# Two token halves through each stage end of a hybrid encoder step

**Profiler page.** How to read it: one execution, slowest core, us unless ns; L and a number is a source line. 1 busy time by engine, 2 the same in 40 slices (tenths; PEclk the granted TensorE clock), 3 DMA queues, 4 the chain that set the end, 5 groups by cost and what they waited for, 6 DMA issues and landing times.

```text
span 2729.5 us, 47230 instructions
## 1 busy us (share of the span) xinstructions
PE 2577.2 (94%) x17816; PEld 2418.3 (89%) x17816; DVE 1718.3 (63%) x3029; ACT 1183.7 (43%) x2273; POOL 359.2 (13%) x406
## 2 busy tenths in 40 slices
PE   6999999999888899999989999999987898999998
PEld 6999998998557799999979999987875697999997
DVE  6667676112656866666786666663855578666666
ACT  5444443323542444444464444433255526444453
POOL 4000000433411200000010000012246321000000
PEclk8999999999999899999989999998999998999998
DMA  3323322243394132123212222222130621222221
GB/s 105 109 93 113 109 68 66 65 116 112 103 321 140 54 93 93 63 71 99 79 47 78 87 84 93 65 60 49 51 94 10 156 62 55 86 78 78 93 82 51
DMA packets 260221, 241.03 MB, mean 88 GB/s; under 512 B 13520, under 2 KB 234944, under 8 KB 260032
## 3 DMA queue, kind: packets, MB, share of 16 engines
q1 hardware_dynamic: 260032, 238.47, 28.4%
HBM read 223.46 MB, written 14.98 MB: 87 GB/s over the span
## 4 chain that ended last, share of the span: by engine, by line
PE 84%; issue 4%; ACT 4%; POOL 3%; DVE 3%; DMA 1%; SPq 0%; POOLq 0%; DVEq 0%; ACTq 0%
PE ps L1723 38%; PE ps L1733 23%; PE ps L1654 12%; PE ps L1814 1%; PE ps L1664 1%; PE ps L1827 1%; PE ps L1804 1%; POOL xbl L755 1%; PE ps L1857 1%; ACT xres L1007 1%; PE ps L1871 1%; PE ps L1887 1%; PE ps L1908 1%; POOL wl L732 1%; POOL big L793 0%
## 5 line engine op out<-in xcount | busy, mean ns | idle before, releaser
L1723 PE MATMUL ps<-xbh,wh 128*128 128x320 f32 x1392 | 432.9, 311 | 20.1 <-issue 20.1
L1723 PE MATMUL ps<-xbl,wh 128*128 128x320 f32 x1392 | 432.1, 310 | 0.0
L1723 PE MATMUL ps<-xbh,wl 128*128 128x320 f32 x1392 | 431.5, 310 | 0.0
L1723 PE MATMUL ps<-xbl,whx 128*128 128x320 f32 x1008 | 311.7, 309 | 0.0
L1723 PE MATMUL ps<-xbh,whx 128*128 128x320 f32 x1008 | 311.6, 309 | 0.0
L1723 PE MATMUL ps<-xbh,wlx 128*128 128x320 f32 x1008 | 311.5, 309 | 0.0
L732 POOL TENSOR_TENSOR wl<-raw,wh 128x1024 fp32r<-128x1024 f32 x56 | 141.1, 2521 | 1152.0 <-ACT wh L873 1152.0
L1723 PEld LDWEIGHTS ps<-xbh,wh 128*128 128x128 f32 x1392 | 264.7, 190 | 21.0 <-issue 21.0
L1309 DVE SCALAR_TENSOR_TENSOR xres<-xres,ps 128x640 f32<-128x640 f32 x160 | 131.3, 820 | 240.3 <-PE ps L1733 240.3
L1723 PEld LDWEIGHTS ps<-xbl,wh 128*128 128x128 f32 x1392 | 264.6, 190 | 0.0
L1723 PEld LDWEIGHTS ps<-xbh,wl 128*128 128x128 f32 x1392 | 264.4, 190 | 0.0
(11 more groups left out here) (318 smaller groups left out, 5597.1 us busy)
## 6 DMA issues: line engine op xcount, KB each, us to landing
raw<-in_ffn_w_gate SPq DMA_DIRECT2D x44, 1024.0 KB, 5.4
raw<-in_ffn_w_up SPq DMA_DIRECT2D x44, 1024.0 KB, 5.4
raw<-in_ffn_w_down SPq DMA_DIRECT2D x64, 512.0 KB, 3.5
a_kc<-in_cache_a_k SPq DMA_DIRECT2D x16, 1024.0 KB, 6.1
a_vc<-in_cache_a_v SPq DMA_DIRECT2D x16, 1024.0 KB, 5.2
raw<-in_ffn_w_down SPq DMA_DIRECT2D x16, 768.0 KB, 4.2
raw<-in_a_w_in SPq DMA_DIRECT2D x24, 512.0 KB, 3.8
raw<-in_b_w_in SPq DMA_DIRECT2D x16, 512.0 KB, 3.8
```

The costliest lines, as they stand in the source:

```text
L1723: mm = nc.tensor.matmul(ps[:, bank, 0:TH], w[:, k, :], xb[:, x, k, :], start=starts and k == 0 and i == 0, stop=k == KH - 1 and i == 2, sk ...
```

**Timings so far.**

| what | value |
|---|---|
| median of 3 runs | 2736.78 us (2731.66 to 2739.13) |
| span of the profiled execution | 2729.5 us |
| PE busy | 2577.2 us (94%) |
| DVE busy | 1718.3 us (63%) |
| ACT busy | 1183.7 us (43%) |
| POOL busy | 359.2 us (13%) |
| chain that ended last | PE 84%, issue 4%, ACT 4%, POOL 3%, DVE 3%, DMA 1% |

**Task.**

```python
def layer_norm(x, g, b):
    mu = jnp.mean(x, axis=-1, keepdims=True)
    var = jnp.mean(jnp.square(x - mu), axis=-1, keepdims=True)
    return (x - mu) * lax.rsqrt(var + LN_EPS) * g + b
def swiglu(x, wg, wu, wd):
    return (jax.nn.silu(x @ wg) * (x @ wu)) @ wd      # D_FF = 2816
for layer in range(2):
    x = layer_norm(ALPHA * x + 0.5 * swiglu(x, *ffn1), ...)
    # layer 0: chunk-band attention; layer 1: top-k sparse attention
    x = layer_norm(ALPHA * x + mixer(x @ w_in) @ w_out, ...)
    x = layer_norm(ALPHA * x + 0.5 * swiglu(x, *ffn2), ...)
```

**Modification.** Every stage end (the last down set, or the whole output projection) is computed for tokens 0 to 319 and then for 320 to 639, from weights that are converted once and kept on chip (`end_weights`, in memory of buffers idle then). The norm of the first half is interleaved with the second half's products, and the norm of the second half with the next stage's first products, which work on the first half. Statistics are taken in chunks of 64 tokens. So that halves can enter separately, pair 0 of each feed-forward stage uses 8 plain block products. The input is loaded as three tiles of tokens, then two, and the output leaves in two halves. The copying of the attention output for the output projection moves from VectorE to ScalarE.

```diff
-            x_low_blocks(2 * KD)
+            end_lows(1, (3, 5, 7))
+            into_ffn(1)
...
+            def square(L, c, d):
+                n = 2 * L + c
+                act.wait_ge(end_taken, end_no(L, c, d))
+                if d >= 2:
+                    act.wait_ge(qsum_done, (KD - 1) * n + max(1, d - 2))
+                nc.scalar.activation(half(square_buf(L)[:, d % 2, :], c), half(xres[:, d, :], c), ACT.Square).then_inc(sq_done, 1)
...
+            def second_half(L, after):          # ScalarE
+                for d in range(KD):
+                    square(L, 1, d)
+                    after(d)
+                    if d == 1:
+                        root(L, 0)
+                    for k in ((), (), (), (), (0, 1), (2, 3), (4,), (5, 6, 7))[d]:
+                        affine(L, 0, k)
...
+            def second_half(L):                 # VectorE
+                for d in range(KD):
+                    take_step(L, 1, d)
+                    if d == 1:
+                        means(L, 0)
+                    if d == 2:
+                        roots(L, 0)
+                    for what, k in ((), (), (), ((centre, 0), (centre, 1), (centre, 2)), ((scale, 0), (centre, 3), (scale, 1)),
+                                    ((scale, 2), (centre, 4), (scale, 3)), ((centre, 5), (scale, 4), (centre, 6)),
+                                    ((scale, 5), (centre, 7), (scale, 6), (scale, 7)))[d]:
+                        what(L, 0, k)
+                means(L, 1)
+                centre(L, 1, 0)
+                centre(L, 1, 1)
+                roots(L, 1)
+                centre(L, 1, 2)
+                for k in range(KD):
+                    scale(L, 1, k)
+                    if k + 3 < KD:
+                        centre(L, 1, k + 3)
...
+            def second_half(L):                 # TensorE
+                for d in range(KD):
+                    end_step(L, 1, d)
+                    if d == 0:
+                        statistics(L, 0)
+                    if d == 2:
+                        spread_out(L, 0, 0)
+                    if d == 3:
+                        spread_out(L, 0, 1)
...
+    PLAIN = 2 * KH                              # KH = 4
+    PLAIN_ORDER = [(q, 0) for q in range(PLAIN - 1)] + [(0, 1), (1, 1), (2, 1), (PLAIN - 1, 0)] + [(q, 1) for q in range(3, PLAIN)]
...
+            def into_ffn(f):                    # GpSimd
+                L = INPUT_OF[f]
+                for k in range(KD):
+                    if k < PLAIN - 1:
+                        low(f, k)
+                    x_low(L, 0, k)
+                for k in range(KD):
+                    if k == KH:
+                        low(f, PLAIN - 1)
+                    x_low(L, 1, k)
+                low_diffs(f)
...
+            project_out(0)                      # TensorE
+            into_ffn(1, normed_late(1))
+            ffn(1)
+            second_half(2)
+            into_ffn(2, normed_late(2))
+            ffn(2)
+            second_half(3)
+            first_pair(b_in, 1, 3)
```

More of the change, by code:

```diff
@@ L362, in blocks, with half, end_bank, square_buf @@
             return ap.rearrange("p (k c) -> p k c", c=P)
+        def half(ap, c):
+            return ap[:, TH * c:TH * (c + 1)]
+        def end_bank(c, d):
+            return ps[:, END_BANK[(KD * c + d) % 4], 0:TH]
+        def square_buf(L):
+            return big[:, 6:8, :] if L == 5 else nat
+        def in_arena(start, n):
+            return arena[:, start // 4:start // 4 + n]
+        def end_weights(L, d):
+            if is_out(L):
+                if d < 2:
+                    return wh[d], wl[d]
+                spots = [2 * KD * T * 2 + 4 * KD * P * i for i in range(9)] + [0, 4 * KD * P, R0]
+                n, starts = KD * P, spots[2 * (d - 2):2 * (d - 2) + 2]
+            else:
+                n = END_TILES * P
+                xb, size = 57344, 4 * KH * TH
+                if L in (0, 3):
+                    places = (4, 5, 3, 0, 1, 2, 6, 7)
+                    starts = (xb + size + 4 * n * places[d], 51200 + 4 * n * d if d < 2 else 4 * n * (d - 2))
+                else:
+                    places = (2, 3, 4, 5, 0, 1, 6, 7)
+                    starts = (xb + 2 * size + 4 * n * places[d], xb + 9 * size + 4 * n * places[d])
+            return tuple(blocks(in_arena(x, n)) for x in starts)
+        xoh, xol = (in_arena(57344 + 4 * KH * TH * 2 + 35840 * i, KD * T).rearrange("p (k n) -> p k n", n=T) for i in range(2))
+        def end_raw(L, d):
+            if is_out(L):
+                return raw[d % 2]
+            v = raw2[:, (END_LOAD + d // 2) % 2, 0:END_TILES * 2 * P].rearrange("p (k c) -> p k c", c=2 * P)
+            return v[:, :, P * (d % 2):P * (d % 2 + 1)]
         def high_of(q):
@@ L402, in h_tiles, with x_block, normed @@
             return v[:, :, :].rearrange("p a (c n) -> p (a c) n", c=2)
[L404 to L409, removed]
+        def x_block(x, k, c):
+            return x[:, HALF_SLOT[k // KH, c], k % KH, :]
+        def normed(L, x, xb, k, c):
+            return half(x[:, k, :], c) if L in (0, 3) else x_block(xb, k, c)
         def ffn_order(pair_step, down_step):
@@ L551, in pair_step, with down_load, down_step @@
                             store_rows(2 * (dp - 2) + kind)
[L553 to L559, removed]
+                def down_load(load, first, tiles, pair):
+                    space(load)
+                    sp.dma_start(raw2[:, load % 2, 0:tiles * 2 * P].rearrange("p (k c) -> p k c", c=2 * P),
+                                 wd[:, first:first + tiles, 2 * P * pair:2 * P * (pair + 1)]).then_inc(f_raw[load % 2], 16)
+                def down_step(g, d):
+                    if d % 2 == 0:
+                        down_load(load_down(g, d), 4 * g, KH, d // 2)
+                for kind in range(2):
+                    pair_step(kind, 0, 0)
                 ffn_order(pair_step, down_step)
+                for pair in range(KH):
+                    down_load(END_LOAD + pair, 4 * (SETS - 1), END_TILES, pair)
             def store_tile(s, cols, dst_p, dst_s):
@@ new lines, in second_half, with out_high @@
+            def second_half(L, after):
[6 more added lines that the diff above has]
+                        affine(L, 0, k)
+            def out_high(k, c, m):
+                if c == 0 and k == 0:
+                    act.wait_ge(o_taken, (m + 1) * UNITS + 2)
+                    act.wait_ge(at_taken, (m + 1) * NP)
+                nc.scalar.activation(half(xoh[:, k, :], c), half(MIX[m]["qT"][:, k, :], c), ACT.Copy).then_inc(oh_ready, 1)
@@ new lines, in into_ffn @@
+            def into_ffn(f):
+                L = INPUT_OF[f]
+                if f:
+                    root(L, 1)
+                    for k in range(KD):
+                        affine(L, 1, k)
+                        if k == 1:
+                            plain_silu(f, 0)
+                        if k == 3:
+                            plain_silu(f, 1)
+                        if k == 5:
+                            high(f, PLAIN - 1)
+                else:
+                    plain_silu(f, 0)
+                    plain_silu(f, 1)
+                    high(f, PLAIN - 1)
+                high(f, 8)
+                high(f, 9)
+                high(f, 10)
+                high_diff(f, 0)
+                plain_silu(f, 2)
+                high(f, 11)
+                plain_silu(f, 3)
+                high(f, 12)
+                high(f, 13)
+                high(f, 14)
@@ L1159, in _ @@
             attention(1)
-            down(b_out, 4, 3)
-            norm(4, split=True)
-            ffn(3, lambda d: None)
-            norm(5, last=True)
+            project_out(1)
+            second_half(4, high_first(3))
+            into_ffn(3)
+            ffn(3)
+            second_half(5, lambda d: None)
+            for k in range(2):
+                y_out(0, k)
+            root(5, 1)
+            for k in range(2, KH):
+                y_out(0, k)
+            for k in range(KD):
+                affine(5, 1, k)
+                y_out(*((0, k + KH) if k < KH else (1, k - KH)))
+            for k in range(KH, KD):
+                y_out(1, k)
         @block.vector
@@ L1195, in clear_sums, with take @@
-            def clear_sums():
-                nc.vector.memset(zsum, 0.0).then_inc(zsum_done, 1)
-                nc.vector.memset(qsum, 0.0).then_inc(qsum_done, 1)
-            def down(base, first, norm, f):
-                clear_sums()
-                with dve.Fori(0, DOWN - 1) as i:
-                    down_step(i + base, i, first, norm)
-                sums(f, 0, 0)
-                def between():
-                    sums(f, 1, 0)
-                    for q in range(3):
-                        low(f, q)
-                down_step(base + DOWN - 1, DOWN - 1, first, norm, final=True, between=between)
+            def take(L, c, d):
+                z = half(xres[:, d, :], c)
+                dve.wait_ge(end_mm, end_no(L, c, d))
```

(133 more changed lines are left out.)

1044 lines of the change are left out of this document (563 added, 481 removed).

**After the run.** New time over old: 1.0192, so slower.

The changed kernel takes 2785.36 us (median of 4 runs, 2784.25 to 2788.66) against 2734.22 us for the kernel before; the ratio is 1.0192, with a 95% interval of 1.0177 to 1.0206. It is slower by some 51 us.

The account below looks back on a forecast made before the run. TensorE, busy 94% of the span, was taken to bound the kernel, with time left to gain at stage ends. Gains of 111 us less 14 and about 10 made 87 us, giving 2650 us, between 2618 and 2692 us.

Parts of the forecast that it names:

- the overlap: At stage ends: first half's norm runs under second half's end products (21 us), second half's norm under first half's plain products (12.3 us).
- 24 us off each entry into a feed-forward stage: Three entries from a norm: of some 29 us lost at each, 4 to 6 stay; 3 x 24 = 72 us gained.
- the 16 us at the projections: Two norms leading into an input projection: some 16 us lost at each, 8 to stay; 2 x 8 = 16 us gained.
- 12 at the start: Before the first down products: about 37 us lost, 24 expected to stay; 12 us counted as gain.
- 8 at the end: After the last down products: 26.6 us lost, 18 expected to stay; 8 us counted as gain.
- The sum: Whole kernel: entries 72, projection norms 16, start 12, end 8, output projections' starts 3, together 111 us; net gain 87 us.
- the added products: Feed-forward stages: 24 more products in each of four, at 0.147 us, cost 14 us.
- some 10 us of statistics: At the norms: small statistics products cost some 2 us per norm, about 10 us in the sum.
- The other side: Stage ends: VectorE and GpSimd's serial splits fall behind, lost time returns beside added products, 2752 us; chance of slower 0.05.
- the sign: Whole kernel: the change makes it faster; chance of faster by over 0.3% given as 0.91.

**Why the prediction was wrong.**

Predicted were 2650 us (2618 to 2692), measured 2785. The change did make the norm's passes half as wide and did lay them beside products, but no stretch of the kernel became shorter, and all seven became longer, by 0.2 to 13.1 us.

**The step that failed is the overlap, above all the one that took 24 us off each entry into a feed-forward stage (72 us), and with it the 16 us at the projections, 12 at the start and 8 at the end.** The sum took 111 us away and charged only the added products and some 10 us of statistics. It let the second half's norm last 14 to 16 us and hide behind 12.3 us of plain products. At the entry into the third stage the second half's end products finished at about 1390.8 us and the last low part of its activations at 1422.8, so it lasted 32 us. The norm of all 640 tokens had taken 25.7 us there before, counted in the same way (1368.5 to 1394.2 us). Then came the load and the splits until the pair products ran packed at 1458.9. Of the 28.7 us lost there before, 4 to 6 were to stay; 31.3 were lost. At the two norms in front of projections 8 of 16 us each were to go; both stretches became 13 us longer. The start became 1.9 us longer and the end 10.9.

**The main cause of the slowdown is how the entries and norms hand work on; 41 of the 51 us lie in three places, taken out one after the other.**

- The change moved four low-part passes of each feed-forward stage from VectorE to GpSimd. While such a pass of about 3 us runs, a VectorE pass with both operands in SBUF can stand until it ends: 3.06 us where 0.68 is usual. Moved alone in the kernel before, these passes cost 17 us; moved back in the changed kernel, they gave 19 us. I saw this move in neither the diff nor the sum.
- The plain pair needs eight weight parts in a ring of seven. The eighth waits for the second half's activations and keeps the up weights' buffer until then, so pair 1's up weights land as late as 1424 us, at the entry into the third stage. With 4 KB of its own for the eighth part (from the second stage on), the kernel took 11.5 us less than without.
- The second half's statistics waited in TensorE's order and for a PSUM bank that the first half's scaling still read. In a bank of their own and placed earlier, they gave 10.7 us.

Another 14 us are the added plain products: 24 a stage, 4 x 24 x 0.147. That term was in the sum; it is counted from the trace and was not run alone. With the three costs out the kernel took 2741.3 us and was still 0.42%, or 11 us, slower than the kernel before. Less those 14 us the halves had then gained some 3 us, where 111 less about 10 were forecast. So the three costs explain the slowdown, but not why the forecast gain isn't there.

**What ate the gain is a second norm that got no shorter, and a stage end that is no longer packed.** With the three costs out, the second half's norm at the entry into the third stage still took 27.4 us (1376.9 to 1404.3 us). The second place was missing in the sum: the last down set, 288 products, ran packed in 42.25 us and takes 49.7 us in the changed kernel at each of its four places, 30 us in all. On the chain at the one in front of the third stage the first half's statistics products between them took 3.3 us, and TensorE waited 2.7 us for low parts of the end weights. With the three costs out it takes 51.2 us there, so they were not its cause. Behind it the way to the next down products is then 9.5 us shorter than before (80.8 against 90.3 us): the overlap does pay there, and the stretch that was to cover it pays the same back. With all low parts of the end weights on VectorE the changed kernel took 2779.8 us, which is within the noise, so how these 7.4 us divide stays open.

**Halving the rows did not halve the norm.** VectorE's centring and scaling went from 0.82 to 0.48 us, one every 0.73 and every 0.40 us. ScalarE's two passes of a block follow each other at 0.55 us each, which makes 16 passes and 8.8 us for either half. The prediction halved 0.78 and 0.91 us, which gives 6.8 us. But 0.78 is the mean of two shapes, and in the kernel before, at this entry, half of ScalarE's passes for the high part, and of GpSimd's for the low part, were of half width already:

```profile
L1004 ACT ACTIVATE xbh<-big,b_t,g_t 128x640 fp32r<-128x640 f32 x4 | 3.6, 912 | 0.0
L1004 ACT ACTIVATE xbh<-big,b_t,g_t 128x320 fp32r<-128x320 f32 x4 | 2.6, 654 | 4.6 <-DVE big L1364 4.6
```

Now all 16 half blocks are written, 16 passes of 0.65 us, so this work grew by a third instead of being cut in two, and GpSimd's with it (11.3 us before, 15.3 after). Without ScalarE's float32 pass in five norms the changed kernel took 11 us less, and without most of the additions for the statistics 15 us less. The chain through statistics, root, spreading and blocks is walked twice, each time with its hand-overs, and while the first half's walk shares VectorE with the second half's products it comes late as well.

**The other side had the right mechanism and too small a price.** It said that VectorE and GpSimd would fall behind at every stage end and the lost time would return beside the added products, for 2752 us. The time was 33 us above that, because it had neither the contention nor the late buffer nor the place of the statistics. VectorE's fullness was confirmed from another side: in the kernel with the three costs taken out, giving it the low parts of the plain quarters as well raised the ratio from 1.0042 to 1.0070.

**Right was the sign at two places, once the costs were out.** In the kernel with the three mended (2741.3 us) the stretches over the output projections (with norms 1 and 4, which lead into the second and fourth feed-forward stages) are 9.2 and 10.6 us shorter than before, though 4.1 us of the latter lie in the mixer ahead of the projection. The entry into the third stage (norm 2) is level (193.65 against 194.11 us) although it holds 24 more products. There the halves do pay. The norms in front of input projections and the last norm stay 8 to 11 us longer each, and that eats it up. Whether they would be better off with whole-width ends was not tried, and how the remaining 8 to 11 us divide between the stage end, VectorE's passes and the hand-overs stays open: moving ScalarE's float32 pass of the second half to VectorE, and then the end weights' low parts too, changed the total by some 3 and 2 us, each within the noise.

**What to carry to other kernels.**

Before work goes to an idle engine, look at what runs beside it: here GpSimd passes on SBUF were not free where VectorE had two-operand SBUF passes on the chain. Cutting this norm in halves hid only the first walk through its chain; the second was as exposed as the whole had been, so count the hand-overs and not the elements. Before halving a row of a profile, ask whether its mean mixes shapes. When one stage of a ring takes one part more than the ring holds, find what that part keeps from being loaded. And put a price on the stretch that is to cover the overlapped work, for it may not stay packed.

**What was not expected of the hardware.**

- A VectorE pass with both operands in SBUF could stand until a GpSimd pass ended (3.46 us beside one of 3.24 us, 3.06 and 3.04 us beside two of 5.32 and 3.40 us, usual 0.68), while passes that read PSUM took 0.48 us between them. GpSimd's pass of 5.32 us began, by the trace, 0.4 us before two VectorE passes of this kind that ran at their usual length.
- GpSimd's own pass took 3.03 us on average for 128x1280 elements in the kernel before with the moved passes, and 3.71 us in the changed kernel's entry.
- ScalarE's affine passes did not scale with width: 0.91 us for 640 columns and 0.65 for 320, one every 0.82 and every 0.55 us.
- Between the second half's root and the first gate activation stands a table load of 1.28 us (at 1410.70 us), inside the second norm. The Trainium skill, "ScalarE: Activation LUTs", section "What ACT_TABLE_LOAD costs", gives about 1283 ns for the load and about 1380 ns for a drain with it. The trace agrees with the first and shows nothing of the second: the next activation starts at 1411.99 us.
